# Twelve in place of eight tiles of output gates and heads between the links of a recursion

### What does this kernel compute?

```
h = rms_norm(x, norm1);  proj = h @ w_in     # -> qkv_a, z, a_raw, b_raw, q_b, k_b, v_b, gate_a, gate_b
q, k, v = silu(conv(qkv_a))                  # short convolution, then l2-normalised q and k
for each chunk:                              # gated delta rule, 4 heads, state S
    v_new = u - w @ S
    o_a   = (q * exp(G)) @ S + qk @ v_new
    S     = S * g_last + kd.T @ v_new
o_a = rms_norm(o_a, gnorm_a) * silu(z)                       # "z": the heads' output gate
o_b = softmax-weighted sum of three dilated attention groups
merged = sigmoid(gate_a) * (o_a @ w_br_a) + sigmoid(gate_b) * (o_b @ w_br_b)
x = x + merged @ w_out;   x = x + square(relu(rms_norm(x, norm2) @ w_up)) @ w_down
return rms_norm(x, final_norm), new caches and states
```

### What does the change do?

The number of EARLY jobs goes from 8 (the four z, gates 0 to 3) to 12 (the four z, gates 0 to 7). Everything else follows from that constant: the order, the banks of gates 4 to 7, their activation, and the width of the bulk sigmoid.

```diff
-FILLERS = 8
+FILLERS = 12
 EARLY = range(job_no("z", 0), job_no("z", 0) + FILLERS)
 JOB_BANK = [6 if n in EARLY else {"q": n % 2, "z": 2 + n % 2, "gate": 2 + n % 2}.get(job[0], n % 4) for n, job in enumerate(JOBS)]
```

### What does the profiler show before the change?

One profiled execution on the slowest core, in us unless ns is written; L12 is line 12 of the kernel. 1 busy time (PEld: TensorE's weight loads), 2 busy tenths in 40 slices (PEclk: granted clock), 3 DMA queues, 4 the chain that ended last, 5 costly groups with the idle time before them and its releaser, 6 DMA issues.

```text
span 569.2 us, 10404 instructions; the slowest of 8 cores (563.2 to 569.2 us)
## 1 busy us (share of the span) xinstructions
PE 528.5 (93%) x4377; PEld 494.3 (87%) x4377; DVE 272.9 (48%) x583; ACT 196.8 (35%) x445; POOL 67.0 (12%) x47
## 2 busy tenths in 40 slices
PE   1999999999999999778899999999999999999995
PEld 0679999999999989676688878789999999999995
DVE  2998467878788950056758574310241211110002
ACT  5823564565342131253553534325102211110001
POOL 0105123434530010121011100000000000000000
PEclk9999999999999999898999999986999999999999
DMA  8952037112235028489200013001899988887861
GB/s 199 315 116 64 12 60 203 38 37 57 73 98 183 1 35 218 155 170 274 99 19 14 25 39 111 20 20 50 251 319 342 326 291 290 287 287 275 290 210 40
DMA packets 41114, 84.22 MB, mean 148 GB/s; under 512 B 17804, under 2 KB 22460, under 8 KB 40892
## 3 DMA queue, kind: packets, MB, share of 16 engines
q1 hardware_dynamic: 38696, 80.85, 47.3%
q10 hardware_dynamic: 2372, 2.70, 1.9%
HBM read 80.01 MB, written 4.83 MB: 149 GB/s over the span
## 4 chain that ended last, share of the span: by engine, by line
PE 74%; DMA 9%; DVE 7%; ACT 4%; SPq 3%; issue 1%; POOL 1%; DVEq 0%; ACTq 0%; POOLq 0%
PE dense L882 27%; PE dense L875 20%; PE dense L865 6%; DMA wR<-in_wbig 6%; PE work L1097 3%; PE work L882 2%; DMA wR_late<-in_wbig 2%; PE dense L1081 2%; PE dense L1012 1%; PE work L901 1%; PE dense L1007 1%; PE dense L1001 1%; SPq L732 1%; DVE wL L816 1%; PE dense L1088 1%
## 5 line engine op out<-in xcount | busy, mean ns | idle before, releaser
L875 PE MATMUL dense<-hH,wH 128*128 128x342 f32 (+3 forms) x288 | 92.7, 322 | 1.8 <-POOL wL L812 1.5
L875 PE MATMUL dense<-hH,wL 128*128 128x342 f32 (+3 forms) x288 | 91.1, 316 | 0.0
L875 PE MATMUL dense<-hL,wH 128*128 128x342 f32 (+3 forms) x288 | 91.1, 316 | 0.0
L875 PEld LDWEIGHTS dense<-hH,wH 128*128 128x128 f32 x288 | 54.3, 188 | 3.3 <-issue 2.2
L875 PEld LDWEIGHTS dense<-hL,wH 128*128 128x128 f32 x288 | 54.2, 188 | 0.2
L875 PEld LDWEIGHTS dense<-hH,wL 128*128 128x128 f32 x288 | 54.2, 188 | 0.0
L812 POOL TENSOR_TENSOR wL<-wR,wH 128x1024 fp32r<-128x1024 f32 x14 | 33.7, 2405 | 133.3 <-ACT wH L808 133.3
L1646 DVE SCALAR_TENSOR_TENSOR cv<-raw,cw_sb,cv 128x1031 f32<-128x1031 f32 x24 | 41.8, 1743 | 15.0 <-ACT cv L1198 14.5
L865 PE MATMUL dense<-wH,hH 128*128 128x256 f32 (+1 forms) x144 | 41.3, 287 | 5.7 <-ACT qs L1176 4.1
L882 PE MATMUL dense<-hown,wR 128*128 128x132 f32 (+1 forms) x352 | 45.8, 291 | 0.7 <-DVE state_s L1505 0.4
L882 PEld LDWEIGHTS dense<-hown,wR 128*128 128x128 f32 x352 | 44.4, 203 | 2.0 <-issue 0.9
(11 more groups left out here) (294 smaller groups left out, 963.3 us busy)
## 6 DMA issues: line engine op xcount, KB each, us to landing
wR<-in_wbig SPq DMA_DIRECT2D x86, 512.0 KB, 5.1
wR_late<-in_wbig SPq DMA_DIRECT2D x36, 512.0 KB, 5.1
rows<-in_x SPq DMA_DIRECT2D x4, 684.0 KB, 15.0
growb<-grow_d ACTq DMA_DIRECT2D x1, 1536.0 KB, 11.5
wR_late<-in_wbr SPq DMA_DIRECT2D x4, 384.0 KB, 8.2
wR<-in_wbr SPq DMA_DIRECT2D x4, 384.0 KB, 10.0
rows<-in_x SPq DMA_DIRECT2D x2, 688.0 KB, 7.8
out_win<-in_cw SPq DMA_DIRECT2D x2, 512.0 KB
```

The costliest lines, as they stand in the source:

```text
L875: ins = PE.matmul(bank[0:m, 0:hi - lo], x, y[:, k, lo:hi], start=(k == 0 and t == 0), stop=(k == KD - 1 and t == len(terms) - 1))
```

### How long did it take before?

| | us |
|---|---|
| time, median of 3 | 574.57 |
| lowest, highest | 574.25, 594.02 |
| the profiled execution's own time | 571.11 |
| its span on the slowest core (core 3) | 569.2 |
| spans of all cores | 563.2 to 569.2 |
| TensorE busy in the span | 528.5 (93%) |
| VectorE, ScalarE, GpSimd busy | 272.9, 196.8, 67.0 |
| share of TensorE in the chain that ended last | 74% |

### Faster or slower?

The edit cost 1.0% of the run time.

The changed kernel takes 579.65 us in the median of 14 runs, the kernel before 573.82 us beside it; the ratio is 1.0101, with a 95% interval of 1.0074 to 1.0127. It is slower by about 1%, 5.8 us. The engines' busy times hardly moved (TensorE 530.5 us after 528.5), so the time is in waits and in the clock. The times given are medians of all runs, and the ratios leave out the runs in which the cores of one die had a lower clock and took longer.

A forecast was written before the change was run, and what follows sets the result against it. TensorE was taken to bound the kernel where the change acts. To 574.6 us came net +2.4 (9.9 added in the block, 7.5 leaving) and +0.6 for the bulk sigmoid; likeliest was given as 577.4 us, range 572.5 to 580.5.

The forecast's parts named there:

- TensorE bounds the kernel there, so a moved tile is worth only the idle time that it fills: Recursion's middle to end: TensorE is busy all but a few tenths of a microsecond at a time.
- The four tiles will join the block, at 9.9 us for four: Block ahead of the last prompt unit's query products: two tiles take 4.97 us, so four more add 9.9 us.
- 7.5 us leave behind the recursion, and 0.6 us comes back for the wider bulk sigmoid: Behind the recursion: tiles cost 1.88 us each, four save 7.5 us; doubled bulk sigmoid in ScalarE's chain adds 0.6 us.
- the order behind the block should stay as it is: Behind the block: the attention's other engines had drained already, so nothing new becomes ready and the order stays; no size given.
- The strongest way not to be slower is the clock: Behind the recursion: a longer dense block or shifted order might keep the clock up, saving 6.0 us, ending at 571.6 us.
- the lost filler: Follow-ups' theory, behind the recursion: with the fill placing nothing, TensorE waits for ScalarE; restoring it gives about 576.8 us.

### Why the kernel got slower, and which steps of the prediction held

**The main cause.** The change made the kernel slower by 1.0% (5.8 us; 1.0074 to 1.0127) through two waits of TensorE, each worth about half. (1) The four moved gates were not dealt out between the links at all; they joined a block ahead of the last prompt unit's query products, where all share one PSUM bank, so that each tile costs 2.44 us there instead of the 1.88 us that it costs in two banks behind the recursion. With the block's gates in two banks in turn, and nothing else changed, the block fell from 14.72 to 11.53 us and the kernel from 1.0101 to 1.0035 of the time before. (2) The fill behind the recursion, a loop of the scheduler that puts gate matmuls between the attention's last steps, stops at gate 8 whatever has been placed early. With gates 0 to 7 gone it placed nothing, no gate was emptied before the ScalarE chain behind the attention, and TensorE waited for that chain: 2.6 us in the median of the cores, against 0.35. With the fill's bound moved on by the four gates, and nothing else changed, the kernel took 1.0052 of the time before; with the bound moved back on the kernel before, 1.0036. With both mended it took 0.9998. The two account for the loss, as far as that ratio can say: the second bank also spares about 1.1 us that the kernel before paid, so a further cost of up to about 0.3% isn't excluded. The clock goes with the second wait. On three of the eight cores, the slowest among them, TensorE stood still for 2.8 to 2.9 us and its clock fell again behind that; these three lost 8.3 to 8.4 us to the lower clock in all, where every core lost 7.0 us before.

**"TensorE bounds the kernel there, so a moved tile is worth only the idle time that it fills": held.** With both waits mended, four tiles that had changed places were worth nothing, 0.9998 (0.9984 to 1.0013). The scheduler found no idle time between the links for them.

**"The four tiles will join the block, at 9.9 us for four": held.** The block went from 4.97 to 14.72 us, 9.75 more, and each tile but the last ended in a wait of 0.37 us for ScalarE to clear the bank, 0.46 us behind the last. The weights were there: the block has no wait for a DMA. The Trainium skill's page "PSUM — Partial Sum Buffer", under "Summary: rules for kernel authors", says to let matmuls go to a different bank, or at least another quadrant, than the one being read. The trace agrees: with two banks in turn, ScalarE emptying one while TensorE filled the other, the block's 96 matmuls ran without a gap.

**"7.5 us leave behind the recursion, and 0.6 us comes back for the wider bulk sigmoid": mis-sized, and this is where the prediction missed.** The stretch from the attention's last transposes to the branch projections gave back only 5.2 us (36.0 to 30.8), where 6.9 were forecast. The step that failed is the sentence that the order behind the block should stay as it is. It looked at what would be ready, and not at the bound of the fill, `job_no("gate", KD)`, which the diff leaves alone but which counts from the same gates. The order changed there: 4 gate matmuls around the attention's last transposes instead of 20. That gave two costs. The sigmoid's table load of 1.28 us moved from a place where nothing waited for ScalarE into the chain that TensorE waits for. In the kernel before with the fill taken away, that chain took 7.83 us on every core instead of 6.40: the load costs 1.43 us there. And TensorE had nothing to do in the gaps of the attention's end, where it now waited 0.69 us for the turned probabilities (the wait in that place before was 0.37 us, for VectorE). No run took these two apart. The wider sigmoid itself was sized a little high: 1.08 us instead of 0.64 makes the chain 0.44 us longer (6.84 us with the fill put back), where 0.6 was taken. The page "ScalarE: Activation LUTs" of the Trainium skill, under "What ACT_TABLE_LOAD costs", has about 1.283 us for the load and about 1.38 us for a drain, 2.66 us in all for every switch to a different set. The trace shows the first (1.28 us) and not the second: in the chain of four loads, 1.30 us passed from the end of the bulk sigmoid to the start of the silu behind it, so the measurement, not the page's sum, gives the price here.

**"The strongest way not to be slower is the clock": did not happen.** Before the change every core lost 7.0 us of full-speed time to the lower level of the clock between the block and the branch projections (the stretch times one less its granted clock). After it the cores lost 5.1 to 8.4 us, 7.5 in the median. The longer dense block did not keep the clock up behind it. On three cores the new wait was followed by a second fall, to 0.87 in the 13 us behind it on the slowest core, so there the clock added to the loss.

**The sum.** The forecast was 577.4 us, +2.8 us; its own terms, 574.6 + 2.4 + 0.6, make 577.6. Measured were 579.65 us, +5.8 us. That the number fell inside the range of 572.5 to 580.5 is owed to the range's width and not to the mechanism, of which the half behind the recursion was missing. Of the missing 3 us the lost filler accounts for 2.1 to 2.8, with the clock that went with it (the fill taken away from the kernel before alone cost 0.36%, put back in the changed one it gained 0.49%). The rest is smaller than the intervals.

### What carries over to other kernels?

Work that is "dealt out between" other work fills idle time only if there is some; look first at where the scheduler put the last tiles of the present number, since more of them go to the same place, and at what a tile costs there (here one bank, 0.5 to 0.6 us a tile). When a constant moves work out of a pool, look for every other line that bounds or counts the same pool: the costly one wasn't in the diff. And a few matmuls ahead of a chain of activation-table loads are worth more than their own time, because they give the other engine its first load in a gap that costs nothing (here the load cost 1.43 us inside the chain).

### What did the runs show of the hardware?

In the kernel before, all eight cores lost 7.0 to 7.1 us to the lower clock between the block and the branch projections. In every kernel whose order was changed there the cores split. With the fill put back in the changed kernel, for example, five lost 6.5 us and three 3.5 us, in one execution of one program. The attention's last products (65 short matmuls) took 4.4 us where they ran at 2.4 GHz throughout and 7.6 us at 1.2 GHz throughout, and 5.2 to 5.9 us where the clock rose on the way. What decides it on a core was not tried. Behind the standing still in front of the gates the clock fell a second time on four cores of all the traces: on three of the changed kernel (waits of 2.79, 2.84 and 2.93 us) and on one with two banks in the block (2.96 us). These were the longest waits there; behind the others, 0.2 to 2.7 us, it stayed up.

Cores that run the same program also reach the same instruction up to 10.7 us apart (338.4 to 349.1 us at the start of the block), more than the whole effect. A comparison of single spans would have been worthless here; the stretches behind a common instruction agreed far better: within 0.01 us for the block in the kernel before and the changed one, and within 0.7 us for the stretch from the block to the attention's last transposes. Where the clock split the cores they too differ, by up to 4.3 us from those transposes to the branch projections in the changed kernel.
